# Earlier issue of two weight transfers, and a last output tile in pieces, in a hybrid decoder layer

### Which function is being tuned?

```python
def layer(x, ...):
    h = rmsnorm(x, norm1_g)
    z = h @ w_in                       # zx | zg | zp
    xc = causal_dwconv(zx, ...)        # 4 taps
    hl = rg_lru(xc, ...)               # gates, then a linear recurrence over time
    lru_out = hl * gelu(zg)
    pool_out = pool_mixer(zp, ...)     # causal means over 2, 4, 8, 16 rows, a small matmul
    x = x + concatenate([lru_out, pool_out]) @ w_out
    h2 = rmsnorm(x, norm2_g)
    u = h2 @ ffn_up                    # 1024 -> 6144
    uc = causal_dwconv(u, ...)         # 3 taps
    x = x + (gelu(gate) * val) @ ffn_down   # gate, val = halves of uc; 3072 -> 1024
    return x, ...
y = rmsnorm(x, final_g)
```

### Which lines change?

GpSimd issues the first two stages of up's weights in pass 3 of 0 to 4 (the fourth), after the first norm's last tile has been formed and its transposes have landed, instead of at the head of pass 4. The last tile of down is computed in pieces of 512, 256 and 256 columns, the last one in a bank of its own. Each piece has its own residual sum, its own sum of squares and its own product with the final gain; GpSimd adds the three sums, and the row factor is multiplied in by halves, each with its own store.

```diff
+Y_PIECES = ((0, 512), (512, 768), (768, 1024))
+Y_BANKS = ((0, 0), (0, 512), (1, 0))
...
             @block.gpsimd
                 for k in range(NSEG):
-                    if k == NSEG - 1:
-                        q.wait_ge(s["v_n1xn"], NTILES)
-                        for r in range(2):
-                            q.wait_ge(s["h1T%d" % r], h1_landed(NTILES - 1)[r])
-                        load_up(0)
-                        load_up(1)
...
                         for j in n1[2:]:
                             rstd1(j)
+                    if k == NSEG - 2:
+                        q.wait_ge(s["v_n1xn"], NTILES)
+                        for r in range(2):
+                            q.wait_ge(s["h1T%d" % r], h1_landed(NTILES - 1)[r])
+                        load_up(0)
+                        load_up(1)
                     if k < SQ_POOL:
                         squares(k)
                     for j in (o[:-1] if k < NSEG - 1 else o)[:1]:
...
+                j, done = NTILES - 1, 2 * NTILES - 2
+                q.wait_ge(s["a_ysq"], j + 1)
+                e.tensor_scalar(out=y_sum(0), in0=y_part(0), scalar1=EPS, scalar2=None, op0=ALU.add).then_inc(s["p_yr"], 1)
+                for i in (1, 2):
+                    q.wait_ge(s["a_ysq"], j + 1 + i)
+                    q.wait_ge(s["p_yr"], done + i)
+                    e.tensor_tensor(out=y_sum(i), in0=y_sum(i - 1), in1=y_part(i), op=ALU.add).then_inc(s["p_yr"], 1)
+                q.wait_ge(s["p_yr"], done + 3)
+                e.tensor_tensor(out=stat(2, j, 2), in0=y_sum(2), in1=mhalf[:, :], op=ALU.pow).then_inc(s["p_yr"], 1)
...
             @block.tensor
+                def down_last(j):
+                    bks = (two(("down", j)), two(("down", j + 1)))
+                    for (a, b), (n, at) in zip(Y_PIECES, Y_BANKS):
+                        half, off = a // 512, a % 512
+                        for c in range(24):
+                            ins = e.matmul(bks[n][:, at:at + b - a], lhsT=actT[:, c, j * 128:(j + 1) * 128], rhs=wd_of(c, half)[:, off:off + b - a],
+                                           start=(c == 0), stop=(c == 23))
+                        ins.then_inc(s["pe_down"], 1)
...
             @block.scalar
+                j = NTILES - 1
+                for i, (a, b) in enumerate(Y_PIECES):
+                    q.wait_ge(s["v_yadd"], j + 1 + i)
+                    act(y_squares_out[:, a:b], xr[j % 3][:, a:b], AF.Square, scale=1.0 / 32.0, accum_out=y_part(i)).then_inc(s["a_ysq"], 1)
...
             @block.vector
+                j = NTILES - 1
...
+                for i, (a, b) in enumerate(Y_PIECES):
+                    n, at = Y_BANKS[i]
+                    q.wait_ge(s["pe_down"], j + 1 + i)
+                    x = xr[j % 3][:, a:b]
+                    e.tensor_tensor(out=x, in0=two_of(("down", j + n))[:, at:at + b - a], in1=x, op=ALU.add).then_inc(s["v_yadd"], 1)
+                    q.wait_ge(s["v_yadd"], j + 1 + i)
+                    e.tensor_tensor(out=yb[j % 2][:, a:b], in0=x, in1=gfr[:, a:b], op=ALU.mult).then_inc(s["v_yg"], 1)
+                q.wait_ge(s["p_yr"], 2 * NTILES + 2)
+                for i in range(2):
+                    cols = slice(512 * i, 512 * i + 512)
+                    q.wait_ge(s["v_yg"], (1, 3)[i])
+                    e.tensor_scalar(out=yb[j % 2][:, cols], in0=yb[j % 2][:, cols], scalar1=stat(2, j, 2), scalar2=None,
+                                    op0=ALU.mult).then_inc(s["v_yst"], 1)
```

More of the change, by code:

```diff
@@ L115 @@
     "v_zero", "v_der", "v_n1xn", "v_zxs", "v_tap", "v_stap", "v_xcb", "v_f1", "v_f", "v_fs", "v_scan", "v_mix",
-    "v_oh", "v_x1", "v_n2xn", "v_ut", "v_yadd", "v_yst",
+    "v_oh", "v_x1", "v_n2xn", "v_ut", "v_yadd", "v_yg", "v_yst",
     "p_set", "p_half", "p_n1r", "p_n2r", "p_yr", "p_gap", "p_pw", "p_a2", "p_f", "p_olc", "p_hc", "p_gm",
@@ L313, in build_program @@
         number_up(pr, si)
-    for j in range(NTILES):
+    for j in range(NTILES + 1):
         use_two(("down", j), "v_yadd", j + 1)
@@ L423, in build_program @@
         gfr = xa[:, 2, :]
+        y_squares_out = xa[:, 3, :]
         cd = Carver(0, NACC * 2 * LMAX + 128)
@@ L437, in stat, with y_part, y_sum @@
             return stats[:, n:n + 1]
+        def y_part(i):
+            return stats[:, 160 + i:161 + i]
+        def y_sum(i):
+            return stats[:, 164 + i:165 + i]
         def bank_of(key):
@@ L567, in _ @@
                     load_x1(j)
-                for j in range(NTILES):
+                for j in range(NTILES - 1):
                     r = tile_row(j)
@@ L573, in _ @@
                         load_x1(j + 3)
-                q.wait_ge(s["out_y0"], 16 * 9)
+                j = NTILES - 1
+                r = tile_row(j)
+                for i in range(2):
+                    cols = slice(512 * i, 512 * i + 512)
+                    q.wait_ge(s["v_yst"], j + 1 + i)
+                    e.dma_start(out=y_d[r:r + 128, cols], in_=yb[j % 2][:, cols]).then_inc(s["out_y%d" % (j % 2)], 16)
+                q.wait_ge(s["out_y0"], 16 * 10)
                 q.wait_ge(s["out_y1"], 16 * 8)
@@ L987, in _ @@
                     down_mm(two_of(("down", j)), j, range(WD_A + WD_B, 24)).then_inc(s["pe_down"], 1)
-                for j in range(4, NTILES):
+                for j in range(4, NTILES - 1):
                     bk = two(("down", j))
@@ L991, in _ @@
                     down_mm(bk, j, range(24)).then_inc(s["pe_down"], 1)
+                down_last(NTILES - 1)
             @block.scalar
@@ L1467, in _ @@
                                            op1=ALU.mult).then_inc(s["v_yst"], 1)
+                j = NTILES - 1
+                q.wait_ge(s["in_r%d" % (j % 3)], 16 * (j // 3 + 1))
+                q.wait_ge(s["out_y%d" % (j % 2)], 16 * (j // 2))
+                for i, (a, b) in enumerate(Y_PIECES):
[6 more added lines that the diff above has]
+                q.wait_ge(s["p_yr"], 2 * NTILES + 2)
+                for i in range(2):
+                    cols = slice(512 * i, 512 * i + 512)
+                    q.wait_ge(s["v_yg"], (1, 3)[i])
+                    e.tensor_scalar(out=yb[j % 2][:, cols], in0=yb[j % 2][:, cols], scalar1=stat(2, j, 2), scalar2=None,
+                                    op0=ALU.mult).then_inc(s["v_yst"], 1)
     return nc
```

### Where does the old version spend its time?

One profiled execution on the slowest core, in us unless ns is written; L12 is line 12 of the kernel. 1 busy time (PEld: TensorE's weight loads), 2 busy tenths in 40 slices (PEclk: granted clock), 3 DMA queues, 4 the chain that ended last, 5 costly groups with the idle time before them and its releaser, 6 DMA issues.

```text
span 765.1 us, 11382 instructions; the slowest of 8 cores (757.2 to 765.1 us)
## 1 busy us (share of the span) xinstructions
PE 709.0 (93%) x3720; PEld 355.7 (46%) x3720; DVE 489.9 (64%) x717; ACT 377.4 (49%) x617; POOL 253.6 (33%) x268
## 2 busy tenths in 40 slices
PE   1688799799889999999999999999999999999995
PEld 1234344344444455555555555555554444444442
DVE  3635969596888888878887878887884042222222
ACT  4289978687754555555555555555552011111011
POOL 6025071406074445425534434433435010000000
PEclk9999999999999999999999999999999999999999
DMA  9988196928995155415324214134028553233321
GB/s 198 145 275 166 29 237 140 247 74 168 214 256 152 49 84 84 62 21 83 47 38 56 31 27 56 14 42 56 3 54 168 123 192 111 83 111 111 110 83 55
DMA packets 77160, 81.40 MB, mean 106 GB/s; under 512 B 31247, under 2 KB 61583, under 8 KB 77086
## 3 DMA queue, kind: packets, MB, share of 16 engines
q1 hardware_dynamic: 41630, 56.13, 25.7%
q0 software_dynamic: 35472, 24.55, 23.3%
HBM read 79.30 MB, written 19.32 MB: 129 GB/s over the span
## 4 chain that ended last, share of the span: by engine, by line
PE 74%; DMA 6%; ACT 6%; issue 5%; DVE 5%; POOL 2%; SPq 1%; DVEq 0%; ACTq 0%; POOLq 0%
PE ps L915 35%; PE ps L977 23%; PE ps L909 10%; ACT sb_arena L998 5%; DMA sb_arena<-w_in 3%; PE ps L829 2%; PE ps L806 2%; DMA sb_H<-sb_arena 2%; DVE sb_arena L1346 1%; ACT L998 1%; DVE sb_arena L1407 1%; POOL sb_arena L662 1%; SPq L494 1%; POOL sb_stats L601 1%; DMA sb_vecs<-vecs 1%
## 5 line engine op out<-in xcount | busy, mean ns | idle before, releaser
L1407 DVE SCALAR_TENSOR_TENSOR sb_arena<-ps,sb_vecs,sb_arena 128x832 f32<-128x832 f32 (+4 forms) x384 | 284.7, 773 | 63.5 <-ACT sb_arena L998 53.3
L915 PE MATMUL ps<-sb_H,sb_xa 128*128 128x418 bf16 (+1 forms) x1536 | 274.6, 339 | 3.8 <-DMA sb_H<-sb_arena 1.9
L998 ACT ACTIVATE sb_arena<-ps,sb_vecs 128x512 f32<-128x512 f32 (+3 forms) x164 | 151.5, 925 | 161.6 <-PE ps L915 134.7
L915 PEld LDWEIGHTS ps<-sb_H,sb_xa 128*128 128x128 bf16 x1536 | 150.1, 98 | 126.5 <-issue 4.6
L998 ACT ACTIVATE sb_arena<-sb_arena 128x832 f32<-128x832 f32 (+5 forms) x118 | 98.8, 847 | 182.7 <-DVE sb_arena L1463 157.2
L644 POOL TENSOR_TENSOR sb_arena<-sb_arena 128x832 bf16<-128x832 f32 (+1 forms) x72 | 125.4, 1741 | 191.6 <-ACT sb_arena L998 156.9
L599 POOL TENSOR_SCALAR sb_stats<-sb_stats 128x1 f32<-128x1 f32 x51 | 15.3, 300 | 283.3 <-ACT sb_arena L998 282.2
L909 PE MATMUL ps<-sb_H,sb_xa 128*128 128x512 bf16 x384 | 86.6, 379 | 0.0
L1463 DVE TENSOR_TENSOR sb_arena<-ps,sb_arena 128x1024 f32<-128x1024 f32 x17 | 20.8, 1223 | 92.9 <-PE ps L977 92.9
L977 PE MATMUL ps<-sb_arena 128*128 128x512 bf16 x340 | 78.9, 379 | 0.0
L977 PE MATMUL ps<-sb_H,sb_arena 128*128 128x512 bf16 x340 | 77.8, 379 | 0.0
(11 more groups left out here) (82 smaller groups left out, 509.8 us busy)
## 6 DMA issues: line engine op xcount, KB each, us to landing
sb_xa<-ffn_up POOLq DMA_DIRECT2D x24, 512.0 KB, 7.5
x1s<-sb_arena SPq DMA_DIRECT2D x17, 512.0 KB, 5.5
sb_arena<-x1s SPq DMA_DIRECT2D x17, 512.0 KB, 4.2
y<-sb_arena SPq DMA_DIRECT2D x17, 512.0 KB, 2.9
sb_xa<-xp SPq DMA_DIRECT2D x16, 512.0 KB, 6.2
sb_arena<-xp SPq DMA_DIRECT2D x16, 512.0 KB, 5.2
sb_arena<-ffn_down POOLq DMA_DIRECT2D x5, 512.0 KB, 9.7
sb_arena<-w_in POOLq DMA_DIRECT2D x2, 1024.0 KB, 28.0
```

Of the source, the lines that this page charges most:

```text
L915: ins = e.matmul(bk[:, SLOT_AT + n0 * i:SLOT_AT + n0 * i + UP_N[i]], lhsT=wt[:, kc, :], rhs=H[:, kc, c0 + n0 * i:c0 + n0 * i + UP_N[i]], s ...
L998: return e.activation(out=out, in_=in_, func=func, **kw)
L1407: e.scalar_tensor_tensor(out=o_, in0=i_, scalar=vcol(V_FCW, a * 48 + ch), in1=o_, op0=ALU.mult, op1=ALU.add).then_inc(s["v_ut"], 1)
```

### How long did it take before?

| | |
|---|---|
| time, median of 3 runs | 767.94 us (764.6 to 863.71) |
| profiled execution, its own time | 766.71 us |
| span of its slowest core (others from 757.2) | 765.1 us |
| TensorE busy | 709.0 us, 93% |
| VectorE / ScalarE / GpSimd busy | 64% / 49% / 33% |
| first weights of up (4 transfers), median issue to landing | 18.9 us |
| DMA share, 150 to 170 us / 170 to 190 us / 190 to 214 us | 0.30 / 0.85 / 1.32 |

### What happened to the run time?

The kernel now needs 0.8% more time.

The changed kernel takes 772.96 us, median of 5 runs, beside 766.49 us for the kernel before in the same five rounds: 1.008 of it, 95% interval 1.0055 to 1.0106. It is slower by about 6 us.

A forecast was written before the change was run, and what follows sets the result against it. The prediction took the serial work behind TensorE's last tile as what could shrink: 1.6 us less at the tail, nothing in the mixer, 767.9 - 1.6, near 766.3 us. It predicted 766.2 us, between 762.5 and 769.

The forecast's parts named there:

- A delay of about 1.9 us and a gain of up to 1.9 us nearly cancel.: Mixer: moving up's first weights to the fourth pass was to change the time by nothing.
- The delay: Fourth pass: 1 to 2 us of GpSimd's weight issue falls behind 176.57 and is handed on, about 1.9 us.
- the way to a slower kernel: Weights crowd out the fourth pass's x tiles, VectorE 5 us late, 3 us back: 770 us; over 2% slower, chance 0.02.
- The gain: Ahead of up's first matmul: transposes no longer meet the weights; TensorE's 1.9 us wait is the most to be won.
- The tail: After TensorE's last tile: pieces shorten the serial work behind it, saving about 1.6 us.
- The shorter add: Tail on VectorE: only a 256-column piece of add and square stays behind TensorE, about 0.9 and 0.7 us less.
- The extra sum on GpSimd: Tail: one added sum on GpSimd, costing about 0.3 us.
- the early store: End of the span: the product, without the gain factor and in halves, lets the first store start early, 0.6 us gained.
- TensorE's last tile: Last tile of down: 24 matmuls of half width may cost TensorE 0.3 us.
- The sum: Whole kernel: 1.6 us less at the tail, nothing in the mixer, 767.9 - 1.6, near 766.3 us.
- term for the mixer: Moving the weights' issue to the fourth pass: delay and gain nearly cancel, counted as nothing.

The follow-up runs named there:

- the tail alone: The change with up's first weights issued at the head of the fifth pass as before, against the kernel before: 765.49 us beside 766.95, ratio 0.9986.

### Why was the prediction wrong?

**The main cause.** Moved into the fourth pass, up's first weights share the DMA engines with the transposes and x tiles that VectorE needs there: a transpose took 12.5 us where it had taken at most 7.3, an x tile (a load of the residual input) some 10.8 us where it had taken at most 5.0, VectorE stood still for 6.1 to 7.9 us on every core, and its taps of the fifth pass came 7.8 us later, counted from that pass's first matmul. With the early issue alone the kernel took 774.22 us beside 766.95; with it put back and the rest of the change kept, 765.49 us. That it is the transfers and not GpSimd's time was shown by holding GpSimd for 4.7 us without moving a transfer: 767.71 us beside 766.60, taps 1.4 us later. With half the weights early the taps came 4.35 us late. Which resource the transfers contend for, the engines' time or something else on their way, no run separates; that the weights took 45.6% of the 16 DMA engines' time between 160 and 200 us, 22.2% before, is what the trace shows of it.

The Trainium skill, on the page "DMA: Bandwidth & Descriptors", section "Issuing engines are not separate DMA queues", says that transfers started by different engines run on the same 16 DMA engines and interleave. The trace agrees: weights issued by GpSimd delayed transfers issued by the sync engine from 7.3 us at most to 12.5.

**The failed step: "A delay of about 1.9 us and a gain of up to 1.9 us nearly cancel."** The sum put the move of the weights at nothing: their issue would hold GpSimd up by about as much as TensorE's wait ahead of up would lose. Both halves were off.

- The delay. The prediction priced it by GpSimd alone, 1 to 2 us of issue in front of the second norm's factors. That term by itself was not too small: with GpSimd held for 4.7 us, longer than the 3.64 of the issue, and no transfer moved, it measured 1.4 us. The transfers' own delay was left out of the sum. It was named as the way to a slower kernel, with VectorE 5 us late, 3 us coming back and 770 us in the end; it was 7.8 us, happened on every core, and of the 3 us only about 1.2 came back, at the tail. The signs were in the trace before: the four transfers took 18.9 us to land, and the DMA engines were at a share of 0.78 between 170 and 186 us, before the weights went out. They were put down as a risk where they belonged in the sum.
- The gain. TensorE's wait of 1.9 us ahead of up's first matmul did vanish. But on most cores it was not a gain, because VectorE sets the pace there: from the fifth pass's first tap to up's first tap it took 34.18 us before, 34.17 after, 34.18 with the early issue alone and 34.17 with GpSimd held, wherever the weights lay. TensorE started up 1.9 us earlier against that tap, and then waited for VectorE, 2.2 to 3.3 us at one place and 0.8 to 2.2 us at another on all cores. From the tap to TensorE's end it took 568.0 us on five of eight cores before and on six with the early issue alone. Two cores on which TensorE's wait had been longest before, 3.6 and 4.8 us, took longer (569.1 and 571.2 us); only on such cores could the move win something. So in the fifth pass the weights' transfers mostly cost VectorE's chain nothing; in the fourth VectorE waits for the transfers beside them.

**The tail: direction right, size smaller.** Forecast was 1.6 us. TensorE's end to the end of the span shrank by 1.2 us, 8.27 to 7.06, and the tail alone ran at 0.9986 of before (0.9967 to 1.0005), about 1.1 us. The shorter add (0.80 us) and square (0.64 us) came near the 0.9 and 0.7 priced. The extra sum on GpSimd, set at 0.3 us, cost nothing: it takes the place of an operation that was there, 0.90 us from the first to the end of the power for 0.94 before. The wrong term is the early store, set at 0.6 us of gain: the product became 0.40 us shorter, but from its end to the end of the span it took 3.8 us with two stores where one had 3.2 (medians of the cores), so this term cost about 0.2 us. Why is open: a kernel with the same two stores, changed only in the buffer of one norm, took 3.1 us there. TensorE's last tile took 10.6 us in pieces for 10.5 before, where 0.3 us more was allowed.

**The sum.** On average over the cores the fifth pass began 0.5 us later, the taps came 7.7 us later after that, 0.4 us was added up to TensorE's end, and 1.1 us was saved at the tail: 7.5 us, and the cores' spans grew by 7.5. The kernel's time is that of its slowest core, and there it was 6.3 us in the profiled executions (765.1 to 771.4): the fifth pass happened to begin 2.6 us earlier on the core that was slowest after (179.5 for 182.1 us), its taps came 7.2 us later, 2.75 us were added up to TensorE's end, where the granted clock fell a second time (shown at the end), and 1.0 was saved at the tail. The forecast also started from 767.94 us, a median of three executions of which one took 863.71; with five the kernel before stands at 766.49. That the change stayed within 2% does not bear out the sum, whose term for the mixer was nothing.

### What carries over to other kernels?

Before a transfer is moved earlier, look at what is on the DMA queues at the new place and who waits for it; where an engine's next step hangs on a transpose or a load with little slack, bytes put beside it are paid for in that engine's time, even when the engine that issues them had nothing else to do, as GpSimd here after 18.98 us of idling. A wait of the busiest engine is worth its length only if no other engine's chain ends a little later: check whether the stretch between two marks of the other engine stays the same. Giving a delayed step one buffer more did not help here, since the next transfer behind it was late as well.

### What did the runs show of the hardware?

The wait moved whole from one kind of transfer to another: freeing the buffer that the transpose held left the taps at 14.72 us after the projection's start, where the change had 14.30, and the wait of 6.1 to 7.9 us for a transpose became waits of 4.7 to 7.9 us for a 512 KB x tile. Four 512 KB transfers that turn float32 into bfloat16 were enough for that.

TensorE's granted clock fell while it stood idle. From the windows of the changed kernel, slowest core (PE busy, PEld busy, DVE busy, ACT busy, POOL busy, granted clock, DMA share, GB/s):

```profile
185.00:190.00 5.00, 2.56 (x12) 0.98 (x10) 0.00 (x0) 0.00 (x0) 0.00 (x0) 1.00 1.40 167
190.00:195.00 5.00, 0.00 (x0) 0.00 (x0) 3.97 (x6) 1.31 (x3) 0.00 (x1) 0.76 1.18 278
195.00:200.00 5.00, 1.39 (x17) 1.20 (x18) 5.00 (x14) 1.84 (x4) 0.79 (x2) 0.50 1.24 177
```

After it ran out of work between 185 and 190 us the granted clock went from 1.00 to 0.50, that is from 2.4 to 1.2 GHz. The Trainium skill, "TensorE: Matmul & The Clock Gate", section "Part 1: The HAM clock gate (the "warmup" mystery)", calls the slow level the default that activity releases; the trace agrees in direction. Here it cost nothing that the stages show, since VectorE's chain of 34.17 us ran over it unchanged.

A second fall did cost time. On the same core TensorE waited 3.3 us for VectorE up to 259.84 us, and its matmuls behind that ran at a lower granted clock:

```profile
255.00:260.00 5.00, 1.71 (x10) 0.79 (x9) 4.90 (x13) 2.13 (x3) 2.60 (x2) 1.00 0.53 139
260.00:265.00 5.00, 5.00 (x20) 2.36 (x19) 2.69 (x3) 0.35 (x1) 0.00 (x0) 0.66 0.20 49
```

Five of the eight cores show it, and from the tap to TensorE's end they took 569.6 to 570.7 us; the three others took 568.0. With the early issue alone two cores show it, at 569.6 and 570.0 us, the six others none, at 568.0. The kernel before shows it on one core, at 570.7. A wait of 2.3 us at that place stands on cores with and without the fall, so that the early issue brings it is not shown.
